# Differential attention rewritten head by head, with the next head's projections between its steps

### Which function is being tuned?

```python
D_MODEL, BATCH, SEQ = 1024, 8, 2048
DIFF_HEAD_DIM, DIFF_HEADS, Q_BLOCK = 64, 8, 128
...
def diff_attention(xn, k_sh, v_sh, w_q, lam_params, subln_g, w_out, lambda_init):
...
    q = (xn @ w_q).reshape(B, S, H, 2, d) * (d ** -0.5)
...
    lam = jnp.exp(jnp.sum(lp[0] * lp[1])) - jnp.exp(jnp.sum(lp[2] * lp[3])) + lambda_init
...
        s = jnp.einsum('bqhcd,bkhcd->bhcqk', qb, k_sh).astype(jnp.float32)
        s = jnp.where(kpos[None, :] <= qpos[:, None], s, -jnp.inf)
        p = jax.nn.softmax(s, axis=-1)
        a = p[:, :, 0] - lam * p[:, :, 1]
        return jnp.einsum('bhqk,bkhe->bqhe', a.astype(v_sh.dtype), v_sh)
...
    o = rms_norm(o, subln_g) * (1.0 - lambda_init)
    return o.reshape(B, S, H * 2 * d) @ w_out
...
                kv = rms_norm(x, kv_norm) @ w_kv
                k_flat, v_flat = jnp.split(kv, 2, axis=-1)
...
            h = diff_attention(rms_norm(x, b_norm_pre[i]), k_sh, v_sh, b_w_q[i],
                               b_lambda[i], b_subln[i], b_w_out[i], lambda_init)
            x = x + rms_norm(h, b_norm_post[i])
```

### What was edited?

The attention is computed the other way round, and its projections move into it.

- `Bp` keeps two normalized copies of x (for keys and values, and for queries) and projects only what head 0 needs: its keys and queries, and the values of heads 0 to 3. The squares are added up on VectorE before one matmul per range.
- The keys and queries of head h+1, and the values of heads 4 to 7, are projected within head h, two or three matmuls of each 8 between the steps, through one PSUM bank that VectorE empties.
- A step is now one block of 128 keys by 512 queries (288 steps, 32 units). The scores of the two maps are two matmuls of 64 rows each; one exponential takes both (1024 columns); the mask is a GpSimd `affine_select` on the probabilities. The outputs are two matmuls of 512 columns with the values stationary. The sums are four matmuls of 256 columns with 32 stationary columns of ones, into four groups of 32 partitions of one bank.
- At a unit's end the reciprocal of the sums goes to DRAM and comes back broadcast over the partitions; VectorE and GpSimd scale and add, and a matmul with ones with `Ln` and `Exp` on ScalarE gives the norm.
- x is stored to DRAM before the attention (its SBUF is used for the attention's buffers) and is loaded range by range in `C`. The first weights load during the end of `F0`, those of `C` in head 7. Weights are laid out on the host so that each load of those for keys, values and queries is contiguous.

Buffers, steps, what is projected when, and the first projections:

```diff
+    xkv = [buf(f"xkv{r}", XN_KV + r * 8 * KB, [8, 512], BF16) for r in RNG]
+    xq = [buf(f"xq{r}", XN_Q + r * 8 * KB, [8, 512], BF16) for r in RNG]
+    kTh = [buf(f"kTh{i}", off, [T], BF16) for i, off in enumerate((O + 64 * KB, O + 123 * KB))]
+    qTh = [buf(f"qTh{i}", off, [T], BF16) for i, off in enumerate((O + 68 * KB, O + 127 * KB))]
+    sqn = buf("sqn", O + 123 * KB, [8, 512], BF16)
+    wvh = buf("wvh", WTS, [8, 512], BF16)
+    wkh = [buf(f"wkh{i}", WTS + (8 + 2 * i) * KB, [8, 128], BF16) for i in range(2)]
+    wqh = [buf(f"wqh{i}", WTS + (12 + 2 * i) * KB, [8, 128], BF16) for i in range(2)]
+    vtk = buf("vtk", O + 91 * KB, [16, 1024], BF16)
...
+    pT = [buf(f"pT{i}", BIG + i * 2 * KB, [2, 512], BF16) for i in range(NP)]
+    rzb = [buf(f"rzb{i}", off, [2, 512], F32) for i, off in enumerate((BIG + 12 * KB, BIG + 24 * KB))]
+    o12 = [buf(f"o12{i}", BIG + (16 + 4 * i) * KB, [2, 512], F32) for i in range(2)]
+    rstd_t = buf("rstd_t", BIG + 28 * KB, [512], F32)
+    sqt = buf("sqt", BIG + 30 * KB, [512], BF16)
...
+    x2_d = nc.dram_tensor("x2_spill", [1024, T], F32).ap().rearrange("(c p) t -> p c t", p=128)
+    z_d = [nc.dram_tensor(f"z_rows{i}", [4, 256], F32).ap() for i in range(2)]
...
+    STEPS = [(h, R, j) for h, R in UNITS for j in range(4 * R + 3)]
+    NSTEP = len(STEPS)
+    END = {u: max(i for i, s in enumerate(STEPS) if s[:2] == u) for u in UNITS}
+    D_SUM, D_PV, D_MUL, D_ADD, D_STAT, D_FIN = 2, 3, 8, 9, 10, 12
+    TAIL = 16
+    def blocks(i):
+        _, R, j = STEPS[i]
+        if j < 4 * R:
+            return [(j, 0, 512, 0)]
+        d = j - 4 * R
+        return [[(j, 0, 512, 0)], [(j, 128, 384, 128)], [(j, 256, 256, 0), (j + 1, 384, 128, 256)]][d]
...
+    def side_tiles(h):
+        t = []
+        if h < 7:
+            t += [(k, h + 1, r) for r in RNG for k in ("k", "q")]
+        if h < 4:
+            t += [("v", 1, 4 * h + n) for n in range(4)]
+        return t
...
+    PRO = [k for r in RNG for k in [("k", 0, r)] + [("v", 0, 4 * r + n) for n in range(4)] + ([("q", 0, 0)] if r == 0 else [])] + [("q", 0, r) for r in RNG[1:]]
+    HSTEP = NSTEP // 8
+    def side_mms(i):
+        h, s = i // HSTEP, i % HSTEP
+        n = 8 * len(side_tiles(h))
+        return range(min(s * n // (HSTEP - 4), n), min((s + 1) * n // (HSTEP - 4), n))
+    def side_done(i):
+        h = i // HSTEP
+        return [side_tiles(h)[m // 8] for m in side_mms(i) if m % 8 == 7]
...
+    def first_weights(pool):
+        pool.wait_ge(F0.up.sem, F0.up[1, 21, 1])
+        pool.dma_start(out=wvh.rearrange("p a b -> p (a b)"), in_=w_v_r[0]).then_inc(*e_wvh.inc(0))
+        for h in range(2):
+            pool.dma_start(out=wkh[h].rearrange("p a b -> p (a b)"), in_=w_k_r[h]).then_inc(*e_wkh[h].inc(h))
+            pool.dma_start(out=wqh[h].rearrange("p a b -> p (a b)"), in_=w_q_r[h]).then_inc(*e_wqh[h].inc(h))
...
+    def spill_sp(sp):
+        for r in RNG:
+            F0.x_done(sp, r)
+            sp.dma_start(out=x2_d[:, :, r * 512:(r + 1) * 512], in_=xr[r]).then_inc(*e_spill[r].inc("out"))
...
+        def stat(r):
+            pe.wait_ge(b_pre.sem, b_pre[r, 2])
             if r > 0:
                 pe.wait_ge(b_ln.sem, b_ln[r - 1])
...
+            pe.matmul(PS(7), lhsT=ones_bf, rhs=sqs[r % 2], start=True, stop=True).then_inc(*b_stat.inc(r))
+        stat(0)
+        stat(1)
+        for i, key in enumerate(PRO):
+            kind, a, b = key
             if i >= 6:
...
+                pe.wait_ge(b_ev.sem, b_ev[PRO[i - 6]])
+            proj_weights(pe, key)
+            if kind == "q":
+                pe.wait_ge(b_xq.sem, b_xq[b, 7])
             else:
...
+                pe.wait_ge(b_xkv.sem, b_xkv[b if kind == "k" else b // 4, 7])
+            proj(pe, PS(i % 6), key, range(8)).then_inc(*b_mm.inc(key))
+            if key == ("v", 0, 3):
+                stat(2)
+            if key == ("v", 0, 7):
+                stat(3)
```

The norms of `Bp` on ScalarE and VectorE:

```diff
+        def squares(r):
+            if r > 0:
+                act.wait_ge(b_pre.sem, b_pre[r - 1, 2])
+            for c in range(0, 8, 2):
+                m = act.activation(out=sqn[:, c:c + 2, :], in_=xr[r][:, c:c + 2, :], func=AF.Square)
+            m.then_inc(*b_sq.inc(r))
+        def root(r):
+            act.wait_ge(b_stat.sem, b_stat[r])
+            if r >= 2:
+                act.wait_ge(b_xq.sem, b_xq[r - 2, 7])
+            act.activation(out=rstd_b[r % 2], in_=PS(7), func=AF.Ln, bias=epsb, scale=1.0).then_inc(*b_ln.inc(r))
             act.wait_ge(b_ln.sem, b_ln[r])
...
+            act.activation(out=rstd_b[r % 2], in_=rstd_b[r % 2], func=AF.Exp, scale=-0.5).then_inc(*b_rs.inc(r))
+        squares(0)
+        root(0)
+        squares(1)
+        root(1)
+        for key in PRO:
+            kind, a, b = key
             act.wait_ge(b_mm.sem, b_mm[key])
...
+            act.mul(out=evict_to(key), in_=PS(PRO.index(key) % 6), mul=0.125 if kind == "q" else 1.0).then_inc(*b_ev.inc(key))
+            if key == ("k", 0, 0):
+                squares(2)
+            if key == ("q", 0, 0):
...
+        def pre(r):
+            dve.wait_ge(b_sq.sem, b_sq[r])
+            dve.tensor_tensor(out=sqn[:, 0:4, :], in0=sqn[:, 0:4, :], in1=sqn[:, 4:8, :], op=ALU.add).then_inc(*b_pre.inc((r, 0)))
+            dve.wait_ge(b_pre.sem, b_pre[r, 0])
+            dve.tensor_tensor(out=sqn[:, 0:2, :], in0=sqn[:, 0:2, :], in1=sqn[:, 2:4, :], op=ALU.add).then_inc(*b_pre.inc((r, 1)))
+            dve.wait_ge(b_pre.sem, b_pre[r, 1])
+            if r >= 2:
+                dve.wait_ge(b_stat.sem, b_stat[r - 2])
+            dve.tensor_tensor(out=sqs[r % 2], in0=sqn[:, 0, :], in1=sqn[:, 1, :], op=ALU.add).then_inc(*b_pre.inc((r, 2)))
+        def norm(r, out, g, e):
             dve.wait_ge(b_rs.sem, b_rs[r])
             for c in range(8):
...
+        pre(0)
+        norm(0, xkv, 2, b_xkv)
+        pre(1)
+        norm(0, xq, 3, b_xq)
+        pre(2)
+        norm(1, xkv, 2, b_xkv)
+        norm(1, xq, 3, b_xq)
+        pre(3)
+        for r in (2, 3):
+            norm(r, xkv, 2, b_xkv)
+            norm(r, xq, 3, b_xq)
+        dve.wait_ge(b_lam.sem, b_lam["neg"])
+        dve.memset(zsc[0:64], 1.0 / 1024).then_inc(*b_lam.inc("one"))
+        dve.tensor_scalar(out=zsc[64:128], in0=neglam[64:128], scalar1=1.0 / 1024, scalar2=None, op0=ALU.mult).then_inc(*b_lam.inc("z"))
```

The attention on GpSimd, on the DMA queue of SyncE, and the scores on TensorE:

```diff
+                d = diag(i)
+                if d is not None:
+                    p = pT[i % NP]
+                    if d < 2:
+                        cut, pattern = p[:, :, d * 128:(d + 1) * 128], [[0, 2], [1, 128]]
+                    else:
+                        cut, pattern = p.rearrange("p m (b c) -> p m b c", b=2)[:, :, :, 0:128], [[0, 2], [0, 2], [1, 128]]
+                    pool.wait_ge(t_p.sem, t_p[i])
+                    pool.affine_select(out=cut, in_=cut, pattern=pattern, compare_op=ALU.is_ge, fill=0.0, base=0, channel_multiplier=-1).then_inc(*t_mk.inc(i))
+            u = ended(i, D_MUL)
+            if u:
+                pool.wait_ge(t_rb[par(u)].sem, t_rb[par(u)][u])
+                pool.wait_ge(t_o.sem, t_o[u, 1])
+                pool.tensor_tensor(out=o12[par(u)][:, 1, :], in0=o12[par(u)][:, 1, :], in1=rzb[par(u)][:, 1, :], op=ALU.mult).then_inc(*t_t.inc(u))
+            u = ended(i, D_ADD)
+            if u:
+                pool.wait_ge(t_add.sem, t_add[u])
+                if before(u):
+                    pool.wait_ge(t_stat.sem, t_stat[before(u)])
+                pool.tensor_tensor(out=sqt, in0=o12[par(u)][:, 0, :], in1=o12[par(u)][:, 0, :], op=ALU.mult).then_inc(*t_sq.inc(u))
...
+    def At_sp(sp):
+        for u in UNITS:
+            z = z_d[par(u)]
+            sp.wait_ge(t_rs.sem, t_rs[u])
+            sp.dma_start(out=z, in_=rz[par(u)][0:128:32, :]).then_inc(*t_rd.inc(u))
+            sp.wait_ge(t_rd.sem, t_rd[u])
+            if before(u, 2):
+                sp.wait_ge(t_u.sem, t_u[before(u, 2)])
+                sp.wait_ge(t_t.sem, t_t[before(u, 2)])
+            sp.dma_start(out=rzb[par(u)].rearrange("p a b -> p (a b)"),
+                         in_=z.rearrange("a b -> (a b)")[None, :].broadcast_to((128, 1024))).then_inc(*t_rb[par(u)].inc(u))
...
+        def p_ready(i):
+            if diag(i) is None:
+                pe.wait_ge(t_p.sem, t_p[i])
             else:
...
+                pe.wait_ge(t_mk.sem, t_mk[i])
+        def front(k):
+            kind, i = SLOTS[k]
+            if k >= 2:
+                was, j = SLOTS[k - 2]
+                if was == "s":
+                    pe.wait_ge(t_p.sem, t_p[j])
+                else:
+                    pe.wait_ge(t_ln.sem, t_ln[j])
+            bank = k % 2 * 2
+            if kind == "n":
+                pe.wait_ge(t_sq.sem, t_sq[i])
+                pe.matmul(PS(bank), lhsT=ones_bf, rhs=sqt, start=True, stop=True).then_inc(*t_stat.inc(i))
+                return
+            h, R, j = STEPS[i]
+            if i == 0:
+                pe.wait_ge(b_ev.sem, b_ev.total)
+            elif i % HSTEP == 0:
```

(162 more changed lines are left out.)

367 lines of the change are left out of this document (100 added, 267 removed).

### Where does the old version spend its time?

The page is one execution under the profiler, slowest core; times in us unless marked ns, Lnnn a source line. Parts: engine busy times, 40 slices in busy tenths (PEclk is TensorE's granted clock), DMA queues, the critical chain, the costliest instruction groups (busy, mean ns, idle before and its releaser), DMA issues.

```text
span 2799.2 us, 37854 instructions; the slowest of 8 cores (2680.2 to 2799.2 us)
## 1 busy us (share of the span) xinstructions
PE 2287.8 (82%) x11568; PEld 1068.2 (38%) x11568; DVE 1236.7 (44%) x2167; ACT 1185.3 (42%) x1979; POOL 687.7 (25%) x670
## 2 busy tenths in 40 slices
PE   4778888856969999995987767777766999999992
PEld 1334444422424444442333444444522344344441
DVE  2434444421257618823241455554425664167603
ACT  2445555542345434432402556666634344234321
POOL 2233333321223304413001111111114232034202
PEclk8889999987989999997898888888777788788885
DMA  9002121013224432432303000000011234323333
GB/s 221 20 8 39 16 31 16 1 33 59 90 47 78 85 70 50 81 68 45 36 1 31 2 1 1 2 1 2 1 31 30 48 66 77 60 38 61 59 63 120
DMA packets 69055, 125.11 MB, mean 45 GB/s; under 512 B 19200, under 2 KB 35840, under 8 KB 68864
## 3 DMA queue, kind: packets, MB, share of 16 engines
q0 software_dynamic: 54864, 94.51, 20.9%
q1 hardware_dynamic: 14000, 28.18, 3.1%
HBM read 208.80 MB, written 8.39 MB: 78 GB/s over the span
## 4 chain that ended last, share of the span: by engine, by line
PE 68%; DVE 11%; issue 7%; ACT 5%; POOL 4%; DMA 4%; DVEq 1%; another core or an unknown queue 0%; POOLq 0%; ACTq 0%
PE psum L900 22%; PE psum L907 12%; PE psum L643 6%; PE psum L355 5%; PE psum L1385 4%; PE psum L365 4%; PE psum L1229 4%; PE psum L1352 3%; PE psum L1218 2%; DVE accsb L1435 1%; DVE ybf L607 1%; PE psum L862 1%; DMA wvg<-a_w_in 1%; DVE hbf L1020 1%; DMA wout<-a_w_out 1%
## 5 line engine op out<-in xcount | busy, mean ns | idle before, releaser
L900 PE MATMUL psum<-xnh,wu 128*128 128x512 bf16 x2816 | 680.7, 410 | 5.9 <-DVE xnh L1011 4.4
L900 PEld LDWEIGHTS psum<-xnh,wu 128*128 128x128 bf16 x2816 | 291.2, 104 | 394.3 <-issue 231.4
L1401 ACT ACTIVATE pT<-psum 128x512 bf16<-128x512 f32 x576 | 301.8, 573 | 187.3 <-PE psum L1352 93.9
L907 PE MATMUL psum<-mT,wd 128*128 128x512 bf16 x1408 | 349.6, 410 | 0.4 <-DMA wd<-w_down 0.4
L847 POOL TENSOR_TENSOR mT<-sgf,acc 128x1024 bf16<-128x1024 bf16 x88 | 192.5, 2187 | 438.9 <-DVE acc L1060 315.9
L1385 PE MATMUL psum<-vaug,pT 128*128 128x129 bf16 x2176 | 243.7, 239 | 54.1 <-DVE accsb L1435 45.7
L1057 DVE SCALAR_TENSOR_TENSOR acc<-psum,small,acc 128x1023 f32<-128x1023 f32 x176 | 225.7, 1283 | 116.0 <-ACT acc L973 106.5
L973 ACT ACTIVATE acc<-psum,small 128x1022 f32<-128x1022 f32 (+1 forms) x176 | 210.4, 1201 | 146.8 <-PE psum L900 123.7
L1060 DVE SCALAR_TENSOR_TENSOR acc<-psum,small,acc 128x1022 f32<-128x1022 f32 x176 | 225.6, 1282 | 18.4
L1385 PEld LDWEIGHTS psum<-vaug,pT 128*128 128x128 bf16 x2176 | 164.7, 106 | 153.0 <-issue 141.6
L907 PEld LDWEIGHTS psum<-mT,wd 128*128 128x128 bf16 x1408 | 146.1, 104 | 193.4 <-issue 111.9
(11 more groups left out here) (157 smaller groups left out, 2854.7 us busy)
## 6 DMA issues: line engine op xcount, KB each, us to landing
wu<-w_up POOLq DMA_DIRECT2D x88, 512.0 KB, 5.2
wd<-w_down POOLq DMA_DIRECT2D x32, 704.0 KB, 6.2
x<-xT SPq DMA_DIRECT2D x4, 2048.0 KB, 27.5
wvg<-a_w_in POOLq DMA_DIRECT2D x8, 1024.0 KB, 26.3
xs<-xT SPq DMA_DIRECT2D x4, 2048.0 KB, 8.4
outT<-x SPq DMA_DIRECT2D x4, 2048.0 KB, 15.3
wqk<-a_w_in POOLq DMA_DIRECT2D x8, 512.0 KB, 5.6
wout<-a_w_out POOLq DMA_DIRECT2D x2, 2048.0 KB, 27.3
```

What stands on the lines that cost most here:

```text
L900: m = pe.matmul(PS(bb + rr), lhsT=self.wu[ws][:, kc, j * 128:(j + 1) * 128], rhs=self.xnh[:, kc, rr * 512:(rr + 1) * 512], start=(kc == 0) ...
L907: m = pe.matmul(PS(self.dbank(i)), lhsT=self.wd[dc % 2][:, k, :], rhs=self.mT[:, k, rr * 512:(rr + 1) * 512], start=(k == 0), stop=(k == 21))
L1401: act.activation(out=pT[i % 3].rearrange("p (a b) -> p a b", a=2)[:, :, c0:256], in_=PS(STB[i % 3]).rearrange("p (a b) -> p a b", a=2)[:, ...
```

### How fast was the old version?

| | |
|---|---|
| time, median of 3 runs (lowest) | 2700.72 us (2698.94) |
| profiled execution, slowest core (core 2) | span 2799.2 us |
| the same execution, core 5 | span 2680.2 us, mean granted TensorE clock 0.914 |
| TensorE busy, slowest core | 2287.8 us, 82% of the span |
| ScalarE, VectorE, GpSimd busy | 1185.3, 1236.7, 687.7 us |
| chain of work that ended last | TensorE 68%, VectorE 11%, issue 7% |

### What was expected?

It took the old attention as bound by two alternating engines, none full. From 2700 us it took 161 (stage in front), 28 (attention) and 13 (weight load), giving 2498; it predicted 2495, 8 times in 10 between 2415 and 2590.

### What happened to the run time?

The kernel now needs 1.2% less time.

| kernel | median us | ratio to the kernel before, 95% interval |
|---|---|---|
| before | 2700.72 | |
| after | 2667.07 | 0.9875 [0.9851, 0.9899] |

A forecast was written before the change was run, and what follows sets the result against it.

The forecast's parts named there:

- The stage in front: Norms and first projections before the attention: with 24 of 96 projection tiles left, about 67 us, 161 less.
- The weight load: Before the output projection: the 13 us load of its weights goes away.
- The reloads of x: Output projection stage: loading x back from DRAM, like storing it, should hide behind other work, at no cost.
- The attention: All heads, with 576 projection matmuls moved in: 400 to 550 us, taken as 465, 28 less than before.
- the waits: In the new attention: 35 us at unit ends plus 30 us for projection tiles waiting for their single bank.
- unit ends cost perhaps 35 us: In the new attention: reciprocal and evictions gate the next sums and outputs, perhaps 35 us in all.
- projection tiles that wait for their single bank 30 us: In the new attention: projection tiles wait for their one PSUM bank, perhaps 30 us in all.
- TensorE's own work: In the new attention: 126 us of projection matmuls plus steps equal to 272 full ones, put at 400 us together.
- the 0.77 and 1.32 that were named: Full attention step: 0.77 us if each set of small matmuls shares the array, 1.32 us if they run one after another.
- The 576 steps are bound by the alternation of two engines: Attention of the kernel before: TensorE and ScalarE busy 44 and 37 of a head's 61 us, exponentials mostly waiting for scores.
- The rival that was named: Attention steps become a chain, the scale's DRAM trip blocks VectorE: 2.5 us a step, attention 720, kernel 2753 us; slower: 0.03.

### Why was the prediction wrong?

The time was forecast at 2495 us, between 2415 and 2590; it is 2667. A change of less than 2%, as it came, had a chance of 0.04. All stage times here are those of core 5.

**The stage in front** (norms and first projections) was put at 67 us, 161 less; it takes 73.1, 158.6 less. This is where the whole gain comes from: TensorE has 24 of 96 projection tiles left there, and it no longer waits for a full second normalization. **The weight load** before the output projection, 13 us, went away as forecast. The reloads of x, which were to hide, did not wholly: two of them, 8.09 and 9.24 us, stand in the chain of that stage, which is 2.7 us longer. Up to the end of the first FFN, where no change was forecast, core 5 takes 11.7 us more, 9.6 of them ahead of all changed code.

**The attention** was put at 465 us, 400 of TensorE's work and 65 of waits. It takes 619.6 us, in which TensorE is busy for 501.7 and idle for 117.9. Before, it was busy for 350.1 and idle for 151.2 of 501.3: the projections that moved in, about 144 us of work, filled only 33 us of its idle time.

**The step that failed is the waits**: "unit ends cost perhaps 35 us" and "projection tiles that wait for their single bank 30 us", 65 in all. That is the main cause of the outcome: TensorE's queue is in order, and in the attention it stops at each unit's end and at many projection tiles for small work of VectorE, ScalarE and GpSimd. At one unit's end it stood still for 1.00, 1.57 and 0.66 us within 5 us, and then its matmuls ran for some 6 us at a granted clock of 0.50. It was shown by taking such work out: with a copy in place of the reciprocal (1.76 us, 32 times) the attention lost 34.5 us, with projection tiles that begin on a step's border 34.3, without the norm 67.4, and with all three 135.6 us of 619.6 (11 of them the norm's own matmuls), and the kernel took 2525.08 us. TensorE was then still idle for 23.4 us, so that the waits with what hangs on them came to 135.6 + 23.4 = 159 us, where 65 were put. The 35 us for unit ends are 1.1 us for each of the 32, reciprocal and evictions together, where the reciprocal alone takes 1.76. The bank was priced about right (30 us against 34). The norm was not priced at all: its matmul stands in TensorE's queue behind VectorE's addition and GpSimd's squares (1.05 us) and takes one of the two score slots in PSUM until ScalarE has done the logarithm (0.69 us). Nor was the granted clock: of the 135.6 us about 30 are busy time of the same matmuls, while it rose from 0.92 to 0.98.

**TensorE's own work** was too small a term as well, 400 us. With the three waits gone TensorE was busy for 460.5 of 483.9 us, and for nearly all of the first 421 (first line; the second is nearly all of head 7):

```profile
1388.00:1809.00 421.00, 418.14 (x2702) 122.37 (x2702) 171.36 (x261) 247.73 (x255) 87.75 (x125) 1.00 0.15 43
1809.00:1872.00 63.00, 42.42 (x310) 13.05 (x306) 21.76 (x35) 33.36 (x35) 15.06 (x17) 0.85 0.41 104
```

A full step costs 0.32 us for scores, 0.22 for sums and 0.54 for outputs, 1.08 us, between the 0.77 and 1.32 that were named but above the 1.01 that 400 us leave room for; projections cost 0.25 us each, not 0.22. That makes 272 x 1.08 + 576 x 0.25 = 438 us. The other 22 were not separated; the masked steps have more and shorter matmuls, and the clock was 0.85 at the end. So of the 155 us by which the attention missed its forecast, waits are 159 - 65 = 94 and work is 60.

**A reading of the kernel before** went wrong ahead of both: "The 576 steps are bound by the alternation of two engines". Its exponentials wait for scores, but TensorE waits for them for only 4.7 us in the whole attention. These are its waits there (us in total, times, longest us):

```profile
PE psum L1368 <- DVE onb L1456: 49.4, 28, 5.7
PE psum L1385 <- DVE accsb L1435: 49.2, 58, 1.0
PE psum L1352 <- DVE qTb L1420: 28.0, 6, 5.2
...
PE psum L1352 <- DVE oT L1420: 11.1, 2, 6.0
PE psum L1385 <- ACT pT L1401: 4.7, 8, 0.9
```

The first two, 98.6 us, are unit ends: the normalized output that TensorE turns and the copy of the accumulators, 1.5 us for each of 64 units. The others, 39.1 us, are the starts of heads. A price for unit ends stood in the trace of before; the rewrite halved their number, and each of its 32 has TensorE wait longer, 2.3 us (31.5 us in all for the squares, 21.4 for the reciprocal, 19.8 for the logarithm).

**What stays open**: what head 7 and the attention's end cost. It has no projections to fill gaps, and after the change it takes 76 us where a head of before took 61. The profile shows part of it: in head 7 the round trip of a unit's scale through DRAM, and at the end the last one, which nothing covers (start us, length us, what, core 5 after):

```profile
1932.32 5.55 DMA z_rows<-rz
1938.04 7.83 DMA rzb<-z_rows
...
1996.56 2.02 DMA z_rows<-rz
1998.75 4.71 DMA rzb<-z_rows
```

The first pair, 13.4 us, runs beside the 2 MB load of the output projection's weights; the last, 6.7 us, runs alone. That the load makes the difference was not tested.

**The rival that was named**, 2.5 us a step and 2753 us, did not come: the attention has 619.6 / 288 = 2.15 us a step. It was right in kind, since work beside TensorE set the time, but not in its parts: the mask on GpSimd (0.41 and 0.67 us) ends no wait of note, and the scale's way through DRAM shows mainly in head 7; what cost the time, the reciprocal, the bank and the norm, it does not name.

### What carries over to other kernels?

Price an engine with an in-order queue by all that stands in its queue, not by its own work: each matmul that waits for something just made on another engine costs the whole hand-over (0.94 us for a copy of 0.69 us), three such costs added up here nearly in full (135.6 us together, 136.2 one by one), and the lower clock around them comes on top. Ask the trace of the kernel before what TensorE waits for, not only what the other engines wait for: 98.6 us of unit ends stood there. When independent work is put between dependent steps, let its tiles begin and end where something else is due to run, since one reordering of the same instructions was worth 34 us here. Check a rewrite part by part: here a stage that became 159 us shorter hid an attention that became 118 us longer.

### What did the runs show of the hardware?

- Small tiles share the array. Two matmuls of 64 rows and 512 columns took 0.32 us in the chain, where 512 columns of full shape take 0.22 us each, and four of 32 columns by 256 took 0.22 us, where in full shape (128 columns of ones) they took 0.44.
- A change of the array's shape costs about 0.11 us: two output matmuls took 0.54 us behind 32-column sums and 0.43 us behind sums with all 128 columns; three projection matmuls took 0.75 us behind 64-row scores and 0.65 us behind outputs. The Trainium skill, TensorEngine Tiling (Array Packing), Key Properties, says that changing the tiling mode, not just the tile, drains the engine. The trace agrees with a cost at each change, 0.10 to 0.11 us.
- VectorE's reciprocal is slow: 1757 ns for 256 columns, where a copy of the same 256 columns out of PSUM takes 423 ns. The Trainium skill, VectorE: DVE Perf Modes, "Walkthrough: the 8-slice pipeline in each mode", says that it is an iterative division with a repeat count of 8. The trace agrees that it takes much longer than a copy, here 4.2 times as long.
- The clock of dense work can halve between short pauses: after pauses of 1.00, 1.57 and 0.66 us at a unit's end the granted clock fell from 1.00 to 0.50 (1.2 GHz) and stood there for about 6 us, more than half of that without a pause. Over whole attentions it was 0.98 with the three waits gone (23 us idle), 0.92 in the kernel after (116 us idle) and 0.84 with most projection matmuls left out (152 us idle); a head of the kernel before had 0.84. The denser attentions here had the higher clock.
